# Row maxima of the differential heads by halves, one root for the head norm, Sqrt tables placed ahead, and two row scalings shared by two engines

## The chip, the cores and the metric

One Trainium2 chip; the same program runs on 8 of its cores, each with its own rows. Time is device microseconds of the slowest core. TensorE multiplies, VectorE (DVE) and ScalarE (ACT) do the element work, GpSimd (POOL) only issues transfers here, and SyncE (SP) issues the weight loads and the stores of the result.

## What is computed

Two layers of a streaming encoder on 512 prompt rows and 32 sample rows, D = 2048, all in float32. Cut to what matters here:

```python
h = rmsnorm(x, g) * (1 + scale) + shift          # scale, shift, gate = silu(c) @ w_ada + b_ada
# layer 0, part A: 8 differential heads; part B: 8 heads over a 512-wide latent
w   = softmax(q1 k1) - lam * softmax(q2 k2)      # chunk-causal mask
o_a = rmsnorm(w @ v, g_subln, 1e-5) * (1 - lam_init)
o_b = (softmax(ql ckv + qp kpe) @ ckv) @ w_uv
x   = x + gate0 * ((concat(o_a, o_b) * silu(z)) @ w_out)
# layer 1: pooled mixer
u, z = split(rmsnorm-modulated(x) @ w_in_pool)
x   = x + gate1 * ((group_map(mean(u) - u) * scale_pool * silu(z)) @ w_out_pool)
y   = rmsnorm(x, g_final)
```

## The kernel before, in words

Each core owns 74 rows plus 15 earlier ones (M = 89 rows) and streams all weights through on-chip memory in units of 128 x 1024 floats (512 KB). SP issues one load per unit in the order of the list `UNITS`; a unit goes to a slot of a ring (13 slots at first, 28 at the end), and SP waits on line 744 until the unit that had the slot before is used up. Units of the kind `vada` are used up by DVE (a matrix-vector product for the conditioning, two `scalar_tensor_tensor` per unit on line 1310, and a small memset on line 1313 that reports the slot free); all others by TensorE.

`build_schedule` writes out one list of steps, and every engine runs through this list in order and does its share of each step. So the place of a step in the list is its place in the queue of every engine that takes part.

In the attention stage there are 16 softmaxes: 0 to 7 are the differential heads (`dp`), 8 to 15 the latent ones (`mp`). The loop gives, per round i: `scores`, `most` and `exp` of softmax i (TensorE, DVE, ACT), a fill, `norm` of i (DVE), `weightsT` of i-1 (TensorE transposes into bank 4, ACT copies to `pt`), a fill, `values` of i-2 (for the latent heads in pairs, one half into bank 7 and one into bank 4), a fill. `fill` takes one item of `pending`, the `vada` units that are due, and one item of `later`. In `later` stand, once the last differential head has its values: `square_o`, then for each half a of the heads `subln` (a product with ones on TensorE and its eviction on DVE), `subln_root` (ACT), `subln_gate` (DVE: a reciprocal of 128x356 and two products), and two steps `subln_high` and `subln_low` for which no engine does anything; then the switch to one row bank and the rounds of the output projection. What is left of `later` after round 17 is emitted without anything between.

`most` of a differential head is one reduction over both score maps (89 x 1088) and one small product; ACT then does the two exponentials:

```python
mine.after(dve.tensor_reduce(t[:, 0:2], PS[0:M, 0:4, 0:HALF]..., AX.XY, ALU.max))
dve.tensor_scalar(t[:, 2:4], t[:, 0:2], -DIFF_SCALE, None, ALU.mult).then_inc(maxed, 1)
```

The scores of the next softmax wait until the exponentials have left the banks (`exped`).

After the attention come the output projection (`out`), the norm of the second layer (`norm1`, then `h1T` transposes), the projections `u`, `pg`, `grp`, `pout`, and `final`. In these, one round is four products of TensorE on four groups of columns at once. `sum` (DVE, lines 1495 and 1497) adds a gated chunk of 512 columns to `x`, `square_x` (ACT, line 1238) squares it, and `norm1` or `final` make the root (ACT, line 1243). ACT then scales `x` to `xn` in four chunks (line 1248) for `norm1`; DVE scales and multiplies by the norm weights `gfin_b` in four chunks for `final` (line 1511), and SP stores each chunk (line 756).

ACT's function tables are loaded by themselves, ahead of the first function that needs another set.

Of the kernel before, what the change touches and what calls it, by code (L numbers as in the profile page):

```python
# [90 lines left out]
class Softmax:  # L91


    def __init__(self, what, x, nth):
        self.what, self.x, self.nth = what, x, nth
        self.banks = 4 if what == "dp" else 2
        self.before_T, self.before_V, self.buffer, self.turned = None, None, None, None
        self.T, self.V, self.V_low = None, None, None
# [24 lines left out]
def build_schedule():  # L123
# [247 lines left out]
    def values(s):  # L371
        if s.what == "dp":
            s.V = lane("values", 7, soft=s)
        elif s.x % 2:
            pair = sm[s.nth - 1], s
            low, high = lane("values", 7, soft=s, part=0), lane("values", 4, soft=s, part=1)
            for f in pair:
                f.V_low, f.V = low, high
        elif s.x:
            unit("uv", s.x // 2 - 1)  # L380
            at = 3 * (HEADS + s.x - 2)
            for go in output[at:min(at + 6, 3 * (KT - STAGGER["out"]))]:
                later.insert(0, go)
        values_done[0] += 1
        if values_done[0] == HEADS:
            more_slots("keys")
            later.append(lambda: add("square_o"))
            for a in range(2):
                later.append(lambda a=a: lane("subln", 7, a=a))
                for kind in ("subln_root", "subln_gate", "subln_high", "subln_low"):  # L390
                    later.append(lambda a=a, kind=kind: add(kind, a=a))
            later.append(one_row_bank)
            later.extend(output[:3 * HEADS])
            later.reverse()
# [148 lines left out]
def program(nc, i, o):  # L543
    keep = ExitStack()
    with keep:
# [127 lines left out]
        x_gated = sem("x_gated"); x_new = sem("x_new"); x_sq = sem("x_sq"); n_var = sem("n_var"); n_std = sem("n_std"); n_ready = sem("n_ready")  # L673
        xn_ready = sem("xn_ready"); u_rows = sem("u_rows"); u_fourth = sem("u_fourth"); pg_rows = sem("pg_rows"); pg_fourth = sem("pg_fourth")
        pg_scaled = sem("pg_scaled"); y_rows = sem("y_rows")
        y_fin = sem("y_fin"); y_done = sem("y_done")
        dve_step = sem("dve_step"); act_step = sem("act_step")
# [58 lines left out]
        def _(sp):  # L736
# [17 lines left out]
            for j in range(4):  # L754
                sp.wait_ge(y_fin, j + 1)
                sp.dma_start(o["y"][:, COL * j:COL * j + COL], x[Y_AT:M, COL * j:COL * j + COL]).then_inc(y_done, 16)
            sp.wait_ge(y_done, 16 * 4)
# [64 lines left out]
        def _(pe):  # L822
# [50 lines left out]
            for s in STEPS:  # L873
# [217 lines left out]
                elif s.kind == "h1T":  # L1091
                    lane_open(s)
                    pe.wait_ge(xn_ready, s.j + 1)
                    turn4(PS[:, s.lane, :], xn[:, s.j * COL:(s.j + 1) * COL], M).then_inc(lane_done[s.lane], 1)
                elif s.kind == "pool":
                    lane_open(s)
                    pe.wait_ge(*((u_rows, s.g + 1) if s.g < 3 else (u_fourth, BLOCKS)))
                    if s.g == 0:
                        pe.wait_ge(late_in, 48)
                    for q in range(4):  # L1100
                        m = mm(PS[:, 4, q * M:(q + 1) * M], u[:, s.g * COL + q * P:s.g * COL + (q + 1) * P], pool_b[:, s.g, :], True, True)
                    m.then_inc(lane_done[4], 1)
                elif s.kind == "yT":
                    lane_open(s)
                    pe.wait_ge(y_rows, gated(0, s.g))
                    turn4(PS[:, s.lane, :], y_row[:, s.g * COL:(s.g + 1) * COL], M).then_inc(lane_done[s.lane], 1)

        @block.scalar
        def _(act):
# [7 lines left out]
            for s in STEPS:  # L1117
# [81 lines left out]
                elif s.kind == "exp":  # L1199
                    f = s.soft  # L1200
                    act.wait_ge(maxed, f.nth + 1)
                    if f.before_T is not None:
# [3 lines left out]
                    if f.what == "dp":  # L1206
                        for e in range(2):
                            ins = act.activation(halves(pd[0:M, f.buffer, e, 0:NK]), PS[0:M, 2 * e:2 * e + 2, 0:HALF], ACT.Exp,
                                                 bias=t[:, 2 + e:3 + e], scale=DIFF_SCALE, accum_out=t[:, 4 + e:5 + e])
# [21 lines left out]
                elif s.kind == "subln_root":  # L1231
                    act.wait_ge(so_var, s.a + 1)
                    rso = flat(pd[:, 0])[:, s.a * 4 * M:(s.a + 1) * 4 * M]
                    act.activation(rso, rso, ACT.Sqrt).then_inc(so_std, 1)
# [5 lines left out]
                elif s.kind in ("norm1", "final"):  # L1240
# [3 lines left out]
                    if layer == 0:  # L1244
                        act.wait_ge(n_ready, 1)
                        for j in range(4):
                            cs = slice(j * COL, (j + 1) * COL)
                            act.activation(xn[:, cs], x[:, cs], ACT.Copy, scale=ss[:, 0, 6:7]).then_inc(xn_ready, 1)
                elif s.kind == "u_out":
# [4 lines left out]
                elif s.kind == "pg_out":  # L1254
# [4 lines left out]
                    act.wait_ge(pg_fourth, BLOCKS)  # L1259
                    act.activation(pg[:, 3 * COL:4 * COL], pg[:, 3 * COL:4 * COL], ACT.Silu).then_inc(pg_rows, 1)  # L1260
                elif s.kind == "pool":
                    act.wait_ge(lane_done[4], s.use + 1)
# [7 lines left out]
        def _(dve):  # L1270
# [19 lines left out]
            for s in STEPS:  # L1290
# [145 lines left out]
                elif s.kind == "most":  # L1436
# [3 lines left out]
                    if f.what == "dp":  # L1440
                        mine.after(dve.tensor_reduce(t[:, 0:2], PS[0:M, 0:4, 0:HALF].rearrange("p (e a) r -> p e a r", e=2), AX.XY, ALU.max))  # L1441
                        dve.tensor_scalar(t[:, 2:4], t[:, 0:2], -DIFF_SCALE, None, ALU.mult).then_inc(maxed, 1)
                    else:
# [29 lines left out]
                elif s.kind == "subln_gate":  # L1473
                    rso = flat(pd[:, 0])[:, s.a * 4 * M:(s.a + 1) * 4 * M]
                    heads = slice(4 * s.a, 4 * s.a + 4)
                    dve.wait_ge(so_std, s.a + 1)
                    mine.after(dve.reciprocal(rso, rso))  # L1477
# [7 lines left out]
                elif s.kind == "sum":  # L1485
# [10 lines left out]
                    dve.wait_ge(x_gated, gated(layer, s.chunk))  # L1496
                    dve.tensor_tensor(x[:, cs], x[:, cs], stage[0:M, s.chunk % 2], ALU.add).then_inc(x_new, 1)
                elif s.kind in ("norm1", "final"):
                    layer = int(s.kind == "final")
# [6 lines left out]
                    if layer:  # L1506
                        dve.wait_ge(n_ready, 2)
                        dve.wait_ge(gfin_in, 16)
                        for j in range(4):
                            cs = slice(j * COL, (j + 1) * COL)  # L1510
                            dve.scalar_tensor_tensor(out=x[:, cs], in0=x[:, cs], scalar=ss[:, 1, 6:7], in1=gfin_b[:, cs],
                                                     op0=ALU.mult, op1=ALU.mult).then_inc(y_fin, 1)
                elif s.kind == "h1T":
# [198 lines left out]
```

## Time and profile before

| | |
|---|---|
| median of 2 runs | 882.89 us (882.32 to 883.45) |
| the profiled execution | 884.34 us |
| its span on the slowest core (core 0) | 882.8 us |
| spans of the other cores | 873.5 to 881.7 us |
| mean granted TensorE clock, cores 0 to 7 | 0.924 to 0.931 |
| busy on core 0: TensorE, DVE, ACT | 744.9, 459.0, 214.3 us |
| moved by DMA | 247.66 MB, mean 281 GB/s |

Times of rows are microseconds from the start of the span of core 0. A clock of 1.00 is 2.4 GHz, 0.50 is 1.2 GHz. A DMA share of 1.00 means that all 16 DMA engines were busy all the time.

### The profile page before, as it was taken

To read this page: it belongs to the slowest core of one execution; us is meant where nothing else is said; L and a number is where in the kernel's file an instruction comes from. 1 tells how busy PE (TensorE), PEld (TensorE's weight loads), DVE (VectorE), ACT (ScalarE), POOL (GpSimd) and SP (SyncE) were. 2 spreads that over 40 slices of the span, in tenths; PEclk is the share of its full clock that TensorE was granted. 3 is DMA by queue.
4 is the path that set the end of the run, shared out by engine and by line. 5 is a ranking of instruction groups with operands and counts; after the bars stand their busy time and mean duration, and the time that the engine had idled before them with its cause. 6 is when DMAs were issued, how large, how long until landed. Compare 5 with 4: busy or idle time off the path is not lost.

```text
span 882.8 us, 13694 instructions; the slowest of 8 cores (873.5 to 882.8 us)
## 1 busy us (share of the span) xinstructions
PE 744.9 (84%) x4722; PEld 468.2 (53%) x4722; DVE 459.0 (52%) x783; ACT 214.3 (24%) x348; POOL 24.1 (3%) x49
## 2 busy tenths in 40 slices
PE   0477797799799986999996869788999779999993
PEld 0125575587477765777763757566663323332330
DVE  3253324445686678877764876666550454002104
ACT  3121202322343435343411323222000220101101
POOL 2000000210000000000001000000000000000000
PEclk9977899899999998999997777899899979999997
DMA  8999999999999896999896976596599999999991
GB/s 211 340 326 327 320 298 319 306 330 220 275 333 312 256 279 200 319 293 320 267 309 186 315 228 206 182 274 221 147 319 331 330 290 330 335 316 332 330 336 48
DMA packets 68051, 247.66 MB, mean 281 GB/s; under 512 B 8504, under 2 KB 8580, under 8 KB 67032
## 3 DMA queue, kind: packets, MB, share of 16 engines
q1 hardware_dynamic: 64752, 235.12, 84.1%
q0 software_dynamic: 3232, 11.68, 4.9%
q8 instruction: 39, 0.64, 0.3%
q14 instruction: 28, 0.23, 0.1%
HBM read 244.93 MB, written 1.84 MB: 280 GB/s over the span
## 4 chain that ended last, share of the span: by engine, by line
PE 57%; DVE 14%; DMA 14%; issue 6%; ACT 4%; SPq 4%; DVEq 1%; ACTq 0%
PE banks L824 56%; DMA w_raw<-in_weights 14%; DVE vada L1310 6%; SPq L753 3%; DVE w_lo L1294 1%; ACT w_hi L1123 1%; PE banks L836 1%; DVE st L1441 1%; DVE stage L1495 1%; DVE xT L1363 1%; DVE pd L1477 1%; ACT h_hi L1183 0%; ACT banks L1158 0%; DVE st L1444 0%; DVE pd L1453 0%
## 5 line engine op out<-in xcount | busy, mean ns | idle before, releaser
L1310 DVE SCALAR_TENSOR_TENSOR vada<-w_raw,cond,vada 128x512 f32<-128x512 f32 x192 | 143.9, 750 | 14.5 <-DVE mod L1323 0.7
L1294 DVE TENSOR_TENSOR w_lo<-w_raw,w_hi 128x1024 fp32r<-128x1024 f32 x97 | 116.3, 1222 | 62.7 <-ACT w_hi L1123 61.9
L824 PE MATMUL banks<-h_hi,w_hi 128*128 128x512 f32 (+1 forms) x336 | 136.4, 406 | 9.0 <-DVE w_lo L1294 9.0
L1123 ACT ACTIVATE w_hi<-w_raw 128x1024 fp32r<-128x1024 f32 x97 | 100.9, 1056 | 150.0 <-PE banks L824 82.8
L824 PE MATMUL banks<-h_lo,w_hi 128*128 128x512 f32 (+1 forms) x336 | 134.0, 399 | 0.0
L824 PE MATMUL banks<-h_hi,w_lo 128*128 128x512 f32 (+1 forms) x336 | 133.8, 398 | 0.0
L824 PE MATMUL banks<-w_raw,cond 128*32 128x256 f32 x576 | 49.4, 466 | 52.1 <-DMA w_raw<-in_weights 37.8
L824 PEld LDWEIGHTS banks<-h_hi,w_hi 128*128 128x128 f32 (+1 forms) x336 | 64.3, 191 | 30.8 <-issue 16.0
L824 PEld LDWEIGHTS banks<-h_hi,w_lo 128*128 128x128 f32 (+1 forms) x336 | 64.1, 191 | 15.0
L824 PEld LDWEIGHTS banks<-h_lo,w_hi 128*128 128x128 f32 (+1 forms) x336 | 64.3, 191 | 14.1
L824 PEld LDWEIGHTS banks<-w_raw,cond 128*32 128x32 f32 x576 | 17.1, 122 | 77.7 <-issue 72.7
L824 PE MATMUL banks<-w_hi,h_hi 128*89 128x512 f32 x112 | 46.6, 416 | 13.8 <-DVE w_lo L1294 13.8
L824 PE MATMUL banks<-w_raw,h 128*32 128x512 f32 (+1 forms) x396 | 48.0, 621 | 1.0 <-DVE h L1517 1.0
L824 PE MATMUL banks<-w_lo,h_hi 128*89 128x512 f32 x112 | 45.2, 404 | 0.0
L824 PE MATMUL banks<-w_hi,h_lo 128*89 128x512 f32 x112 | 45.0, 402 | 0.0
L824 PE MATMUL banks<-ckvT,qlp 128*89 128x272 f32 x128 | 35.3, 423 | 5.7 <-ACT pm L1212 3.8
L1323 DVE TENSOR_TENSOR mod<-banks,c_biasT 128x4 f32<-128x4 f32 x24 | 3.9, 161 | 68.8 <-PE banks L824 68.4
L824 PE MATMUL banks<-pt,ckv_p 128*128 128x178 f32 x160 | 29.9, 350 | 7.6 <-ACT pt L1222 7.6
L1495 DVE TENSOR_TENSOR stage<-banks,gate_b 89x512 f32<-89x512 f32 (+2 forms) x12 | 8.3, 690 | 51.0 <-PE banks L824 50.5
L824 PEld LDWEIGHTS banks<-pt,ckv_p 128*128 128x128 f32 x160 | 28.5, 216 | 9.8 <-issue 9.8
L824 PEld LDWEIGHTS banks<-ckvT,qlp 128*89 128x89 f32 x128 | 20.9, 168 | 17.5 <-issue 10.0
L824 PEld LDWEIGHTS banks<-w_hi,h_hi 128*89 128x89 f32 x112 | 17.9, 160 | 22.9 <-issue 16.4
(236 smaller groups left out, 859.0 us busy)
## 6 DMA issues: line engine op xcount, KB each, us to landing
w_raw<-in_weights SPq DMA_DIRECT2D x353, 512.0 KB, 10.4
over_keys<-in_weights SPq DMA_DIRECT2D x54, 512.0 KB, 16.0
over_hi<-in_weights SPq DMA_DIRECT2D x32, 512.0 KB, 13.9
xT<-in_xT SPq DMA_DIRECT2D x4, 1024.0 KB, 14.1
v_p<-in_given_v POOLq DMA_DIRECT2D x5, 512.0 KB, 27.6
kT<-in_given_k POOLq DMA_DIRECT2D x4, 544.0 KB, 13.6
given_c<-in_given_c POOLq DMA_DIRECT2D x1, 1024.0 KB, 20.8
x<-in_x_rows POOLq DMA_DIRECT2D x1, 712.0 KB, 9.9
```

The lines of the kernel that those rows point to most:

```text
L753: sp.dma_start(place_of(s.slot), i["weights"][s.unit]).then_inc(raw_in[s.slot], 16)
L824: return pe.matmul(out, lhsT, rhs, start=start, stop=stop)
L836: m = pe.transpose(dst[0:width, q * n_rows:(q + 1) * n_rows], src[:, q * width:(q + 1) * width], c["ident"][0:n_rows, 0:n_rows])
L1123: act.activation(hi[:, w.high], raw[:, w.slot], ACT.Copy).then_inc(w_upper, 1)
L1294: dve.tensor_tensor(lo[:, w.slot], raw[:, w.slot], hi[:, w.high].bitcast(F32), ALU.subtract).then_inc(w_lower, 1)
L1310: dve.scalar_tensor_tensor(out=acc, in0=w, scalar=cond[:, k:k + 1], in1=acc, op0=ALU.mult, op1=ALU.add).then_inc(vada_sum, 1)
L1323: dve.tensor_tensor(mod[:, which, ks], PS[:, s.bank, 0:4], c["biasT"][:, which, ks], ALU.add).then_inc(free, 1)
L1363: dve.scalar_tensor_tensor(out=xT[:, k], in0=row_mask[:], scalar=mod[:, 0, k:k + 1], in1=xT[:, k], op0=ALU.mult, op1=ALU.add).then_inc(x_s ...
L1441: mine.after(dve.tensor_reduce(t[:, 0:2], PS[0:M, 0:4, 0:HALF].rearrange("p (e a) r -> p e a r", e=2), AX.XY, ALU.max))
L1477: mine.after(dve.reciprocal(rso, rso))
L1495: dve.tensor_tensor(stage[rows, s.chunk % 2], src, gate_b[rows, layer, cs], ALU.mult).then_inc(x_gated, 1)
```

## The change

Five edits.

1. `most` of a differential head does its two maps one after the other: two reductions of 89 x 544, each with its small product and its own count on `maxed`. The first exponential waits for the first count alone, the second for the second.
2. In `later`, both `subln` come first, then one `subln_root` over all 712 columns, then the two `subln_gate`. The steps that did nothing are dropped.
3. A Sqrt of one element on ACT is put into `load_x` (end of the attention) and at the end of `pg_out`, so that the table is fetched there.
4. `norm1`: ACT scales chunks 0 and 2 of `xn`, DVE chunks 1 and 3, each with a semaphore of its own.
5. `final`: as soon as a chunk of `x` is summed, DVE multiplies it by the norm weights into `gfin_b`. After the root, DVE scales chunks 0 and 2 and ACT chunks 1 and 3; the stores take them from `gfin_b`.

```diff
-            for a in range(2):
-                later.append(lambda a=a: lane("subln", 7, a=a))
-                for kind in ("subln_root", "subln_gate", "subln_high", "subln_low"):
-                    later.append(lambda a=a, kind=kind: add(kind, a=a))
+            later.append(lambda: lane("subln", 7, a=0))
+            later.append(lambda: lane("subln", 7, a=1))
+            later.append(lambda: add("subln_root"))
+            later.append(lambda: add("subln_gate", a=0))
+            later.append(lambda: add("subln_gate", a=1))
...
-                sp.wait_ge(y_fin, j + 1)
-                sp.dma_start(o["y"][...], x[Y_AT:M, ...]).then_inc(y_done, 16)
+                sp.wait_ge(y_fin[j], 1)
+                sp.dma_start(o["y"][...], gfin_b[Y_AT:M, ...]).then_inc(y_done, 16)
...
-                    act.wait_ge(maxed, f.nth + 1)
+                    act.wait_ge(maxed, f.maxed - (f.what == "dp"))
...
                         for e in range(2):
+                            if e:
+                                act.wait_ge(maxed, f.maxed)
...
-                    act.wait_ge(so_var, s.a + 1)
-                    rso = flat(pd[:, 0])[:, s.a * 4 * M:(s.a + 1) * 4 * M]
+                    act.wait_ge(so_var, 2)
+                    rso = flat(pd[:, 0])[:, 0:8 * M]
...
-                        for j in range(4):
+                        for j in (0, 2):
-                            act.activation(xn[:, cs], x[:, cs], ACT.Copy, scale=ss[:, 0, 6:7]).then_inc(xn_ready, 1)
+                            act.activation(xn[:, cs], x[:, cs], ACT.Copy, scale=ss[:, 0, 6:7]).then_inc(xn_ready[j], 1)
+                    else:
+                        act.wait_ge(x_final, 4)
+                        act.wait_ge(n_ready, 2)
+                        for j in (1, 3):
+                            act.activation(gfin_b[:, cs], gfin_b[:, cs], ACT.Copy, scale=ss[:, 1, 6:7]).then_inc(y_fin[j], 1)
+                elif s.kind == "load_x":
+                    act.activation(lam_w[0:1, 4:5], ones[0:1, 0:1], ACT.Sqrt)
...
+                    act.activation(lam_w[0:1, 4:5], ones[0:1, 0:1], ACT.Sqrt)      # end of pg_out
...
-                        mine.after(dve.tensor_reduce(t[:, 0:2], PS[0:M, 0:4, 0:HALF]..., AX.XY, ALU.max))
-                        dve.tensor_scalar(t[:, 2:4], t[:, 0:2], -DIFF_SCALE, None, ALU.mult).then_inc(maxed, 1)
+                        for e in range(2):
+                            mine.after(dve.tensor_reduce(t[:, e:e + 1], PS[0:M, 2 * e:2 * e + 2, 0:HALF], AX.XY, ALU.max))
+                            dve.tensor_scalar(t[:, 2 + e:3 + e], t[:, e:e + 1], -DIFF_SCALE, None, ALU.mult).then_inc(maxed, 1)
...
-                    dve.wait_ge(so_std, s.a + 1)
+                    dve.wait_ge(so_std, 1)
...
                     dve.tensor_tensor(x[:, cs], x[:, cs], stage[0:M, s.chunk % 2], ALU.add).then_inc(x_new, 1)
+                    if layer:
+                        dve.wait_ge(x_new, 4 + s.chunk + 1)
+                        if s.chunk == 0:
+                            dve.wait_ge(gfin_in, 16)
+                        dve.tensor_tensor(gfin_b[:, cs], x[:, cs], gfin_b[:, cs], ALU.mult).then_inc(x_final, 1)
...
-                        dve.wait_ge(gfin_in, 16)
-                        for j in range(4):
-                            dve.scalar_tensor_tensor(out=x[:, cs], in0=x[:, cs], scalar=ss[:, 1, 6:7], in1=gfin_b[:, cs], ...).then_inc(y_fin, 1)
+                        for j in (0, 2):
+                            dve.tensor_scalar(gfin_b[:, cs], gfin_b[:, cs], ss[:, 1, 6:7], None, ALU.mult).then_inc(y_fin[j], 1)
+                    else:
+                        dve.wait_ge(n_ready, 1)
+                        for j in (1, 3):
+                            dve.tensor_scalar(xn[:, cs], x[:, cs], ss[:, 0, 6:7], None, ALU.mult).then_inc(xn_ready[j], 1)
```

## Rows read from the trace of the kernel before

**Rows 1.** The page: span, DMA by 40 slices, shares of the last chain.

```profile
span 882.8 us, 13694 instructions; the slowest of 8 cores (873.5 to 882.8 us)
...
DMA  8999999999999896999896976596599999999991
...
PE 57%; DVE 14%; DMA 14%; issue 6%; ACT 4%; SPq 4%; DVEq 1%; ACTq 0%
```

**Rows 2.** Busy by stretch: length, PE, PEld, DVE, ACT, POOL, granted clock, DMA share, GB/s.

```profile
708.00:722.00 14.00, 10.45 (x68) 3.77 (x72) 6.67 (x20) 3.92 (x6) 1.43 (x3) 0.64 1.00 270
```

**Rows 3.** The same columns, a stretch late in the attention stage.

```profile
620.00:640.00 20.00, 20.00 (x116) 12.07 (x116) 10.65 (x24) 1.23 (x3) 0.00 (x0) 0.94 0.59 160
```

**Rows 4.** SP's waits from 590 to 640: total us, times, longest.

```profile
SPq L744 <- DVE lam_w L1313: 41.5, 11, 6.0
```

**Rows 5.** Timeline, softmax 1: start, busy, engine, line; in brackets idle before it.

```profile
484.55 1.29 DVE L1441 TENSOR_REDUCE st<-banks 89x2 f32<-89x1088 f32 x1
...
486.05 0.42 DVE L1281 TENSOR_TENSOR qpe<-banks,c_cosq 89x256 f32<-89x256 f32 x1
...
486.90 0.70 ACT L1208 ACTIVATE pd<-banks,st 89x544 f32<-89x544 f32 x1
...
487.50 0.20 ACT L1208 ACTIVATION_READ_ACCUMULATOR pd<-banks,st 89x1 f32 x1
```

**Rows 6.** Timeline, DVE at softmax 8, a latent one.

```profile
559.86 0.72 DVE L1444 TENSOR_REDUCE st<-banks 89x1 f32<-89x544 f32 x1 [3.73 <-PE banks L824]
...
560.86 1.60 DVE L1310 SCALAR_TENSOR_TENSOR vada<-w_raw,cond,vada 128x512 f32<-128x512 f32 x2
```

**Rows 7.** DVE's waits from 474 to 660: total us, times, longest.

```profile
DVE st L1441 <- PE banks L824: 9.8, 3, 4.5
```

**Rows 8.** Timeline around the two head-norm gates: DVE, ACT, then PE.

```profile
584.21 2.38 DVE L1477 RECIPROCAL pd<-pd 128x356 f32<-128x356 f32 x1
...
584.70 3.22 PE L824 MATMUL banks<-pt,ckv_p 128*128 128x178 f32 x20
...
587.84 0.71 DVE L1444 TENSOR_REDUCE st<-banks 89x1 f32<-89x544 f32 x1
...
588.94 1.28 ACT L1212 ACT_TABLE_LOAD   x1 [7.04 <-DVE st L1445]
...
591.71 4.91 PE L824 MATMUL banks<-pt,ckv_p 128*128 128x178 f32 x20 [3.80 <-ACT pt L1222]
...
616.89 5.96 PE L824 MATMUL banks<-pt,ckv_p 128*128 128x178 f32 x20 [3.84 <-ACT pt L1222]
```

**Rows 9.** Stretches again, the columns of rows 2, at lower clocks.

```profile
591.70:596.60 4.90, 4.89 (x21) 4.90 (x22) 1.94 (x5) 0.00 (x0) 0.00 (x0) 0.66 1.01 318
...
519.00:540.00 21.00, 18.50 (x89) 15.55 (x89) 11.63 (x24) 4.87 (x13) 0.54 (x1) 0.50 0.49 156
```

**Rows 10.** Timeline: prices of a scaling on DVE and on ACT.

```profile
476.27 0.49 DVE L1307 TENSOR_SCALAR vada<-w_raw,cond 128x512 f32<-128x512 f32 x1
...
709.73 2.56 ACT L1248 ACTIVATE pg<-x,ss 89x512 f32<-89x512 f32 x4 [0.35 <-DVE ss L1504]
```

**Rows 11.** Timeline, ACT after the two places of edit 3.

```profile
690.02 0.59 ACT L1168 ACTIVATE gate_b<-banks 89x512 f32<-89x512 f32 x1 [38.57 <-PE banks L824]
...
812.79 0.47 ACT L1266 ACTIVATE y<-banks 128x356 f32<-128x356 f32 x1 [3.59 <-PE banks L836]
```

**Rows 12.** Timeline of the end: DVE sum, ACT root, DVE scaling, SP stores.

```profile
870.10 0.69 DVE L1497 TENSOR_TENSOR x<-x,stage 89x512 f32<-89x512 f32 x1
...
875.16 1.28 ACT L1243 ACT_TABLE_LOAD   x1 [0.59 <-DVE ss L1502]
876.46 0.20 ACT L1243 ACTIVATE ss<-ss 89x1 f32<-89x1 f32 x1
...
877.45 2.73 DVE L1511 SCALAR_TENSOR_TENSOR x<-x,ss,gfin_b 89x512 f32<-89x512 f32 x4 [0.53 <-DVE ss L1504]
878.26 2.30 SPq L756 DMA_DIRECT2D out_y<-x  x4
```

More of the change, by code:

```diff
@@ L95, in __init__ @@
         self.what, self.x, self.nth = what, x, nth
-        self.banks = 4 if what == "dp" else 2
+        self.maxed = 2 * nth + 2 if what == "dp" else HEADS + nth + 1
         self.before_T, self.before_V, self.buffer, self.turned = None, None, None, None
@@ L673, in program @@
         x_gated = sem("x_gated"); x_new = sem("x_new"); x_sq = sem("x_sq"); n_var = sem("n_var"); n_std = sem("n_std"); n_ready = sem("n_ready")
-        xn_ready = sem("xn_ready"); u_rows = sem("u_rows"); u_fourth = sem("u_fourth"); pg_rows = sem("pg_rows"); pg_fourth = sem("pg_fourth")
+        xn_ready = [sem(f"xn_ready{j}") for j in range(4)]; x_final = sem("x_final"); u_rows = sem("u_rows"); u_fourth = sem("u_fourth"); pg_rows = sem("pg_rows"); pg_fourth = sem("pg_fourth")
         pg_scaled = sem("pg_scaled"); y_rows = sem("y_rows")
-        y_fin = sem("y_fin"); y_done = sem("y_done")
+        y_fin = [sem(f"y_fin{j}") for j in range(4)]; y_done = sem("y_done")
         dve_step = sem("dve_step"); act_step = sem("act_step")
@@ L754, in _ @@
             for j in range(4):
-                sp.wait_ge(y_fin, j + 1)
-                sp.dma_start(o["y"][:, COL * j:COL * j + COL], x[Y_AT:M, COL * j:COL * j + COL]).then_inc(y_done, 16)
+                sp.wait_ge(y_fin[j], 1)
+                sp.dma_start(o["y"][:, COL * j:COL * j + COL], gfin_b[Y_AT:M, COL * j:COL * j + COL]).then_inc(y_done, 16)
             sp.wait_ge(y_done, 16 * 4)
@@ L1092, in _ @@
                     lane_open(s)
-                    pe.wait_ge(xn_ready, s.j + 1)
+                    pe.wait_ge(xn_ready[s.j], 1)
                     turn4(PS[:, s.lane, :], xn[:, s.j * COL:(s.j + 1) * COL], M).then_inc(lane_done[s.lane], 1)
@@ L1245, in _ @@
                         act.wait_ge(n_ready, 1)
-                        for j in range(4):
+                        for j in (0, 2):
                             cs = slice(j * COL, (j + 1) * COL)
-                            act.activation(xn[:, cs], x[:, cs], ACT.Copy, scale=ss[:, 0, 6:7]).then_inc(xn_ready, 1)
+                            act.activation(xn[:, cs], x[:, cs], ACT.Copy, scale=ss[:, 0, 6:7]).then_inc(xn_ready[j], 1)
[3 more added lines that the diff above has]
+                        for j in (1, 3):
+                            cs = slice(j * COL, (j + 1) * COL)
+                            act.activation(gfin_b[:, cs], gfin_b[:, cs], ACT.Copy, scale=ss[:, 1, 6:7]).then_inc(y_fin[j], 1)
+                elif s.kind == "load_x":
+                    act.activation(lam_w[0:1, 4:5], ones[0:1, 0:1], ACT.Sqrt)
                 elif s.kind == "u_out":
@@ L1440, in _ @@
                     if f.what == "dp":
-                        mine.after(dve.tensor_reduce(t[:, 0:2], PS[0:M, 0:4, 0:HALF].rearrange("p (e a) r -> p e a r", e=2), AX.XY, ALU.max))
-                        dve.tensor_scalar(t[:, 2:4], t[:, 0:2], -DIFF_SCALE, None, ALU.mult).then_inc(maxed, 1)
+                        for e in range(2):
+                            mine.after(dve.tensor_reduce(t[:, e:e + 1], PS[0:M, 2 * e:2 * e + 2, 0:HALF], AX.XY, ALU.max))
+                            dve.tensor_scalar(t[:, 2 + e:3 + e], t[:, e:e + 1], -DIFF_SCALE, None, ALU.mult).then_inc(maxed, 1)
                     else:
@@ L1507, in _ @@
                         dve.wait_ge(n_ready, 2)
-                        dve.wait_ge(gfin_in, 16)
-                        for j in range(4):
+                        for j in (0, 2):
                             cs = slice(j * COL, (j + 1) * COL)
-                            dve.scalar_tensor_tensor(out=x[:, cs], in0=x[:, cs], scalar=ss[:, 1, 6:7], in1=gfin_b[:, cs],
-                                                     op0=ALU.mult, op1=ALU.mult).then_inc(y_fin, 1)
+                            dve.tensor_scalar(gfin_b[:, cs], gfin_b[:, cs], ss[:, 1, 6:7], None, ALU.mult).then_inc(y_fin[j], 1)
+                    else:
+                        dve.wait_ge(n_ready, 1)
+                        for j in (1, 3):
+                            cs = slice(j * COL, (j + 1) * COL)
+                            dve.tensor_scalar(xn[:, cs], x[:, cs], ss[:, 0, 6:7], None, ALU.mult).then_inc(xn_ready[j], 1)
                 elif s.kind == "h1T":
```

## The prediction

> **What bounds the kernel now.** I read the page first, then stretches, then SP's waits, and last the timelines at the edited steps. The page [rows 1] shows a chain that is 57% TensorE and only 14% DVE, 14% DMA and 4% ACT. That share hides two regimes, and the slices of the DMA engines separate them. In the ten slices from 640 to 861 (22 us each) DMA is at 90% or more [rows 1]; around the norm of the second layer, 708 to 722, TensorE stands still for a quarter of the time, but the DMA share is still 1.00 [rows 2]. There the stream of weights is the floor: what any engine saves in the middle only lets it wait for the same unit at an earlier time. In the attention stage it is the other way round. In the two slices ahead of 640 DMA has 6 and 5 tenths [rows 1], from 620 to 640 a share of 0.59 [rows 3], and SP waits 41.5 us of 50 for DVE to free slots of `vada` units [rows 4]. So a transfer starts there when an engine has got on, and time saved there moves the start of the saturated stream, and with it the end, one for one. The reader is to see that the place of an edit decides: attention (edits 1 and 2) counts in full, edit 4 counts for nothing, and the tail behind the last weight (edit 5) counts in full again.
>
> **Edit 1, maxima by halves.** Before, a differential head takes DVE from 484.55 to the next operation at 486.05, 1.50 us, and the second exponential with its accumulator ends at 487.70, 3.15 behind the start [rows 5]. A latent head has exactly the reduction that now comes twice, 89 x 544: 559.86 to the next operation at 560.86, 1.00 [rows 6]. Two of them are 2.00, so DVE has 0.50 more per head, 4.0 in all. The second exponential can start at about 2.00 + 0.15 (the 0.15 is a guess at the release, bounded by the 0.85 between 486.05 and 486.90 [rows 5]) and takes 0.80 (486.90 to 487.70), so it ends at 2.95 instead of 3.15: 0.20 earlier. The first one starts sooner, but the banks are given to the next scores only when both are through. Which of the two counts depends on who is late: DVE waited for the scores ahead of three of the eight reductions [rows 7]; in the other five DVE came straight from other work and is the late one. So 5 x 0.50 - 3 x 0.20 = +1.9 us. The bounds are -1.6 (8 x -0.20) and +4.0 (8 x 0.50). The new wait stands in ACT's queue between the two exponentials; behind it are the copies to `pt`, and for those TensorE waits, but both come after the second exponential anyway.
>
> **Edit 2, one root.** This is the large term. In the list before, the first gate (reciprocal 2.38 and two products, 584.21 until the next reduction at 587.84, 3.63) stands in DVE's queue right ahead of the maximum of softmax 11, although the TensorE work behind those scores began at 584.70 [rows 8]. Behind the maximum ACT has to fetch the exp table again (588.94, 1.28), since the root had taken it out, and only then come the exponential and the copy to `pt` that frees bank 4, for which the second half of the values waits: TensorE idles 3.80 and then takes 4.91 for 20 products that took 3.22 just before [rows 8]; in that stretch, right behind the idle time, the granted clock is 0.66, between its two levels of 1.2 and 2.4 GHz [rows 9]. The second gate does the same two rounds later: 3.84 idle and 5.96 for the 20 products. Both together cost 3.80 + 3.84 + (4.91 - 3.22) + (5.96 - 3.22) = 12.1 us.
>
> After the change I place the steps by counting fills. The second `subln` takes the place of the first root, the single root that of the first gate. The first gate takes the next `later` place, which is behind the maximum of softmax 11, and the second gate the one after, behind `norm` of 11. The maximum then starts when the scores are there, some 3 us earlier; one exp reload still follows. Two rounds later there is neither gate nor root nor reload. The price is DVE's: two gates in one round, 2 x 3.63 = 7.3 us, with a `vada` unit beside each. I count 0.5 for the second `subln` ahead of the scores, 0.8 for the idle time at the reload that stays, and 1.2 in which the copy that frees bank 4 stands behind the second gate. That is 12.1 - 2.5 = -9.6 us. Whether that is too much is the largest unknown: the least that must go is the pair of table loads, 2 x 1.28 = -2.6, the most is all 12.1.
>
> Five fills are freed, so the projection's rounds and their units move ahead by five places in TensorE's, SP's and DVE's lists. The rounds that were left for the end of the loop fill idle time now, which the 9.6 already uses; the `vada` units behind them are loaded some three units later, which the ring of 28 covers. If that cover were gone, DVE would wait for one load of 512 KB, about 1.9 us at 270 GB/s [rows 2]. POOL passes nothing. The root waits for both evictions, and behind it on ACT wait the next exponential and its copy; the second eviction is on DVE ahead of that same maximum, so it is not late. The second `subln` waits on TensorE for the eviction of the first, with the scores of 11 queued behind; that is the 0.5 above.
>
> **Edit 3, tables ahead.** At `load_x` ACT has idled 38.57 us before its next work, at the end of `pg_out` 3.59 [rows 11]; 1.28 and a tiny root fit into both. Nothing is charged; without that cover it would be 1.5 each.
>
> **Edit 4, norm of the second layer.** The first transposes come earlier by one load, 1.28, and the second chunk by one scaling of 0.6 (a fourth of 2.56 [rows 10]). The stream is saturated there, so 0; bounds 0 and -1.3, the latter if TensorE and not DMA sets the time behind it.
>
> **Edit 5, the tail.** Behind the last weight all is serial [rows 12]. The product with the norm weights for chunk 2 now stands ahead of the sum of chunk 3: one 89x512 operation, 0.69, and its gap, +0.8. That for chunk 3 runs beside ACT's square. The table load (875.16, 1.28) goes. The four scalings took 2.73; now DVE does two at 0.49 and ACT two in half of 2.56 [rows 10], 1.3 in parallel. The stores then no longer come at the pace of the scalings but at that of SP, so I take -1.2 and not -1.4. Sum +0.8 - 1.3 - 1.2 = -1.7; bounds -1.0 and -2.3 (the stores wholly at SP's pace, or the added product hidden).
>
> A row to weigh here: the load ends at 876.44 and the root starts at 876.46 [rows 12], so a switch shows 1.28 and nothing behind it. The Trainium skill (ScalarE: Activation LUTs, What ACT_TABLE_LOAD costs) puts a switch at 1.28 plus a drain of 1.38, 2.66 in all. By that page the tail would gain 1.4 more, and the sum below would be 10.8.
>
> **Sum.** +1.9 - 9.6 + 0 - 1.7 = -9.4 us. On the profiled execution's own 884.3 (span 882.8 and 1.5 around it) this is 874.9; on the median of the runs, 882.9, which is 1.4 lower, it is 873.5.
>
> **Rivals.** First, only the tail counts: two gates in one round make DVE as late as before, and edit 1 takes the rest, so the start of the saturated stream stays. For it speaks that SP waits for DVE there [rows 4] and that DVE gets 4 us more work; against it that the gates' own time does not grow and the reloads halve. 882.9 - 1.7 = 881.2.
>
> Second, slower: the longer DVE queue in the differential heads opens TensorE gaps that keep it at the lower clock. From 519 to 540 it ran 18.5 busy us at a granted 0.50, the 1.2 GHz level, after idling for DVE [rows 9]. A second such stretch would double what is about 9.3 us of work: +9.3, with +4.0 from all eight maxima, less the 2.6 of the loads and the 1.7 of the tail, 882.9 + 9.0 = 891.9. It decides from the point where DVE's 0.50 per head makes one more idle gap of about 3 us ahead of a long run of products. Against it: five heads that are late already make the gaps only longer by a half.
>
> Third, edit 4 counts as well, because TensorE has 57% of the chain [rows 1] and the stream might follow it: 873.5 - 1.3 = 872.2. Fourth, a switch costs more than its own row, by time in which ACT empties itself ahead of the load: ACT idled 0.59 there [rows 12], which bounds it, 873.5 - 0.6 = 872.9; against it, the wait for the variance explains that idle time too. By the Trainium skill (ScalarE: Activation LUTs, What ACT_TABLE_LOAD costs) it would be 1.4 and 872.1. Fifth, the change does not do what it says, with the roots' loads still at the roots: the tail keeps its 1.28, 874.8.
>
> **Chances.** Forecast 0.58, only the tail 0.18, slower 0.07, edit 4 counts 0.10, dearer switch 0.02, loads not moved 0.05. The bounds added up reach from -1.6 - 12.1 - 1.3 - 2.3 = -17.3 (865.6) to +4.0 - 2.6 - 1.0 = +0.4 (883.3); all at one end at once is unlikely, so 866 to 882 holds the forecast and every rival but the slower one. A measurement of this kernel can tell about 2% from no change, 17.7 us; below 865.2 only all good ends together would come, 0.04, above 900.5 only a slower case larger than I priced, 0.02, and 0.94 lie between.
>
> **What would show it.** Right: two reductions per differential head, about 2.0 apart from first to next operation; one Sqrt and one exp load between 575 and 625 instead of two and two; a TensorE gap of under 1.5 us in place of each 3.8; DMA saturated from about 632 instead of 640; no load at the final root and a last chunk of scaling within 1.4 of the reciprocal; the norm of the second layer 1 to 2 us shorter and the end not following it. Wrong: a new gap on TensorE behind the two gates as long as the old ones, most maxima of the differential heads later by more than the 1.9 in sum, or a DMA that runs dry behind 640.

## Result and the profile after

The changed kernel runs in 873.08 us (median of 7 runs, 871.75 to 873.83), the kernel before, in the same job, in 882.51 (6 runs, 882.02 to 883.45). The ratio is 0.9889 [0.9877, 0.9901], that is 9.8 us less [10.9 to 8.7]; forecast were 9.4. By the bound of 2% this is no change, but the interval excludes zero. The profiled execution took 873.11 us; its slowest core is core 1, of before it was core 0. Cores of one execution differ by 12 us, so a difference of one or two us between these two traces proves nothing; the timed runs below decide that.

The page of the kernel after, with the rows that answer to [rows 1]:

```profile
span 871.5 us, 13735 instructions; the slowest of 8 cores (859.7 to 871.5 us)
...
DMA  8999999999999886999795975588699999999991
...
PE 59%; DVE 14%; DMA 14%; issue 6%; ACT 4%; SPq 2%; DVEq 1%; ACTq 0%
```

The shares of the chain hardly tell the two kernels apart; the place of the gates does. The timeline there, answering to [rows 8] (start, busy, engine, line, operation; in brackets the idle time before it and what ended it):

```profile
581.48 0.84 PE L825 MATMUL banks<-stage,ones 128*128 128x356 f32 x2 [0.50 <-DVE pd L1483]
...
584.71 1.28 ACT L1237 ACT_TABLE_LOAD   x1 [3.04 <-DVE lam_w L1485]
...
587.01 0.72 DVE L1457 TENSOR_REDUCE st<-banks 89x1 f32<-89x544 f32 x1 [0.49 <-PE banks L825]
587.12 3.22 PE L825 MATMUL banks<-pt,ckv_p 128*128 128x178 f32 x20
...
588.11 1.28 ACT L1215 ACT_TABLE_LOAD   x1 [1.31 <-DVE st L1458]
...
589.82 2.38 DVE L1490 RECIPROCAL pd<-pd 128x356 f32<-128x356 f32 x1
...
590.89 3.26 PE L825 MATMUL banks<-pt,ckv_p 128*128 128x178 f32 x20 [0.55 <-ACT pt L1225]
...
595.66 2.38 DVE L1490 RECIPROCAL pd<-pd 128x356 f32<-128x356 f32 x1
...
600.49 0.57 PE L837 MATMUL banks<-c_ident,pm 89*128 89x89 f32 x5 [0.76 <-DVE ol L1478]
...
612.97 6.31 PE L825 MATMUL banks<-pt,ckv_p 128*128 128x178 f32 x40
```

One Sqrt load (L1237) and one exp load (L1215) are left of two and two. The maximum of softmax 11 (587.01) now waits for the scores and not for a gate, so the values behind it idle 0.55 us in place of 3.80 and take 3.26 in place of 4.91. Two rounds later the 40 products run in one piece, where before 3.84 of idle time stood between them. What the change pays is the 0.50 at the second `subln` and the 0.76 behind the second gate.

How that reaches the end is in the stretches (length, PE, PEld, DVE, ACT, POOL busy, granted clock, DMA share, GB/s). Before:

```profile
575.00:632.00 57.00, 49.06 (x265) 38.27 (x263) 35.40 (x72) 12.39 (x21) 0.00 (x0) 0.91 0.68 208
600.00:630.00 30.00, 26.16 (x143) 20.21 (x141) 16.69 (x33) 5.70 (x10) 0.00 (x0) 0.89 0.45 152
630.00:634.00 4.00, 4.00 (x35) 2.20 (x33) 3.32 (x9) 1.05 (x3) 0.00 (x0) 1.00 0.73 158
...
630.00:632.00 2.00, 2.00 (x19) 1.13 (x17) 1.68 (x4) 1.05 (x3) 0.00 (x0) 1.00 0.53 88
632.00:634.00 2.00, 2.00 (x19) 1.07 (x17) 1.64 (x6) 0.00 (x0) 0.00 (x0) 1.00 0.94 227
```

and after:

```profile
575.00:632.00 57.00, 55.18 (x332) 38.10 (x331) 39.58 (x81) 9.74 (x18) 0.00 (x0) 0.99 0.78 259
600.00:630.00 30.00, 29.51 (x199) 19.45 (x199) 17.80 (x41) 3.81 (x9) 0.00 (x0) 1.00 0.60 217
630.00:634.00 4.00, 4.00 (x24) 2.53 (x17) 3.54 (x7) 0.00 (x0) 0.00 (x0) 1.00 0.96 266
```

TensorE's idle time in the 57 us fell from 7.9 to 1.8, and its clock rose from 0.91 to 0.99. Busy time by clock gives an estimate of the work done: 49.06 x 0.91 = 44.6 and 55.18 x 0.99 = 54.6, 10.0 us more at the 2.4 GHz level. Slots come free earlier, and from 600 to 634 the DMA moves 30 x (217 - 152) + 4 x (266 - 158) = 2,380 us x GB/s, 2.4 MB more. At the 320 or so GB/s of the stretch from 640 to 860 (325 before, 315 after), those are 7.4 us of the stream, already through when it becomes the floor. The wider stretch gives more: 475 to 560, 560 to 600 and 600 to 640 have 253, 242 and 168 GB/s before and 247, 258 and 237 after, which by the same working is 9.0 us. SP's waits from 590 to 640 say the same: in all 29.3 us for DVE and 10.2 for TensorE, where the kernel before has 41.5 for DVE [rows 4] and 7.0 for TensorE, 9.0 more.

```profile
SPq L745 <- DVE lam_w L1325: 29.3, 11, 5.9
SPq L745 <- PE banks L825: 10.2, 2, 6.8
```

Differential heads after (softmax 0, then softmax 1; compare [rows 5]):

```profile
475.82 0.72 DVE L1454 TENSOR_REDUCE st<-banks 89x1 f32<-89x544 f32 x1 [2.40 <-PE banks L825]
...
477.71 0.49 DVE L1319 TENSOR_SCALAR vada<-w_raw,cond 128x512 f32<-128x512 f32 x1
...
485.08 0.72 DVE L1454 TENSOR_REDUCE st<-banks 89x1 f32<-89x544 f32 x1
485.91 0.15 DVE L1455 TENSOR_SCALAR st<-st 89x1 f32<-89x1 f32 x1
485.98 0.71 DVE L1454 TENSOR_REDUCE st<-banks 89x1 f32<-89x544 f32 x1
...
487.04 0.71 ACT L1211 ACTIVATE pd<-banks,st 89x544 f32<-89x544 f32 x1
...
487.65 0.19 ACT L1211 ACTIVATION_READ_ACCUMULATOR pd<-banks,st 89x1 f32 x1
```

In softmax 1 the second reduction starts 0.90 behind the first, not 1.00: it overlaps the small product of the first. The second exponential's accumulator ends at 487.84, 2.76 behind the start, against 3.15 before. From the first maximum to that of softmax 8 this core took 561.80 - 475.82 = 85.98, core 0 of before 559.86 - 474.70 = 85.16: 0.8 more, within what two cores differ by.

The end, answering to [rows 12]:

```profile
860.34 0.69 DVE L1510 TENSOR_TENSOR x<-x,stage 89x512 f32<-89x512 f32 x1
...
861.13 0.69 DVE L1515 TENSOR_TENSOR gfin_b<-x,gfin_b 89x512 f32<-89x512 f32 x1
...
865.97 0.15 DVE L1520 TENSOR_SCALAR ss<-ss 89x1 f32<-89x1 f32 x1
866.21 0.20 ACT L1246 ACTIVATE ss<-ss 89x1 f32<-89x1 f32 x1 [0.60 <-DVE ss L1520]
866.51 0.16 DVE L1522 RECIPROCAL ss<-ss 89x1 f32<-89x1 f32 x1 [0.40 <-ACT ss L1246]
866.77 1.33 ACT L1257 ACTIVATE gfin_b<-gfin_b,ss 89x512 f32<-89x512 f32 x2 [0.35 <-DVE ss L1522]
866.78 0.88 DVE L1528 TENSOR_SCALAR gfin_b<-gfin_b,ss 89x512 f32<-89x512 f32 x2
```

No load stands at the root, and the last scaling ends 1.43 behind the reciprocal's end. From the sum of chunk 2 to the end of the span it takes 871.5 - 860.3 = 11.2 us, where before it took 882.8 - 870.1 = 12.7: 1.5 less.

### The profile page after: what moved, and what is told of

It is laid out like the page before. It is cut to its first block, busy times and chain, and to the rows that moved or that the text cites. A ratio compares the mean times of both kernels' runs of the same rounds, so it can differ in the third digit from the quotient of the medians.

```text
span 871.5 us, 13735 instructions; the slowest of 8 cores (859.7 to 871.5 us)
## 1 busy us (share of the span) xinstructions
PE 740.0 (85%) x4722; PEld 461.6 (53%) x4722; DVE 462.1 (53%) x803; ACT 213.5 (24%) x347; POOL 24.3 (3%) x49
## 4 chain that ended last, share of the span: by engine, by line
PE 59%; DVE 14%; DMA 14%; issue 6%; ACT 4%; SPq 2%; DVEq 1%; ACTq 0%
PE banks L825 58%; DMA w_raw<-in_weights 14%; DVE vada L1322 5%; SPq L754 2%; DVE w_lo L1306 1%; PE banks L837 1%; ACT w_hi L1124 1%; DVE st L1454 1%; DVE stage L1508 1%; DVE xT L1375 1%; DVE pd L1490 1%; ACT h_hi L1184 0%; ACT banks L1159 0%; DVE pd L1466 0%; DVE ckv_p L1399 0%
## 5 line engine op out<-in xcount | busy, mean ns | idle before, releaser
L825 PE MATMUL banks<-over_keys,h 128*32 128x512 f32 (+1 forms) x240 | 29.5, 593 | 0.0
L825 PE MATMUL banks<-w_raw,y 128*32 128x512 f32 (+1 forms) x228 | 26.7, 595 | 1.6 <-DMA w_raw<-in_weights 1.4
## 6 DMA issues: line engine op xcount, KB each, us to landing
x<-in_x_rows POOLq DMA_DIRECT2D x1, 712.0 KB, 12.1
```

The lines of the kernel that those rows point to most:

```text
L825: return pe.matmul(out, lhsT, rhs, start=start, stop=stop)
```

## The experiments

Theory: the gain is edit 2's, because TensorE no longer stands still at the gates; the tail gives 1 to 2 us, edit 1 takes about as much, edit 4 nothing. Rivals: only the tail counts; the pairs of table loads alone make edit 2's gain; it comes from the rounds moved ahead; a switch costs more than its load; time saved at the second norm counts too. Microseconds are (ratio - 1) x 882.5.

**Each edit alone, on the kernel before.** Edit 1:

```diff
-  tensor_reduce(t[:, 0:2], both maps); tensor_scalar(t[:, 2:4], ...)    # one count
+  for e in range(2): tensor_reduce(t[:, e:e + 1], map e); tensor_scalar(t[:, 2 + e:3 + e], ...)
```

> The kernel before with edit 1 alone (maxima of the differential heads by halves). My step says +1.9 us, 884.4; the trace of the changed kernel, where the stretch from the first maximum to that of softmax 8 is 0.8 to 0.9 us longer than before, says +0.9. Rival A: all eight reductions are on the path, +4.0. Rival B: the earlier exponential wins in every head, -1.6.

Measured 1.0011 [0.9998, 1.0023], +1.0 us [-0.2, +2.0]. That is about half of the forecast, though the interval still holds the +1.9 and also nothing at all. Its trace can't say more: the slowest core went from the first maximum (474.26) to that of softmax 8 (558.42) in 84.16, 1.0 less than the 85.16 of before.

Edit 2:

```diff
-  subln a=0, root 0, gate 0, none, none, subln a=1, root 1, gate 1, none, none
+  subln a=0, subln a=1, root over 712 columns, gate 0, gate 1
```

> The kernel before with edit 2 alone (one root, gates behind it, empty steps dropped). My step says -9.6 us, 872.9, with DMA saturated about 9 us earlier. Rival (only the pair of table loads leaves the path, the gates cost what they did): -2.6, 879.9.

Measured 0.9911 [0.9891, 0.9932], -7.9 us [-9.6, -6.0]. That only the tail counts is refuted: without a change to the tail most of the gain is there.

Edits 3 and 4 for the norm of layer 2:

```diff
+  Sqrt of one element on ACT in load_x
-  for j in range(4): act.activation(xn[:, cs], x[:, cs], ACT.Copy, scale=...)
+  ACT: j in (0, 2);  DVE: tensor_scalar for j in (1, 3)
```

> The kernel before with edit 4 and the Sqrt table ahead of it (the half of edit 3 at the end of the attention). The stretch from the variance to the first transposes should be 1.3 us shorter. If the stream of weights is the floor behind it: 0, 882.5. Rival (TensorE sets the time there): -1.3, 881.2.

Measured 1.0000 [0.9984, 1.0016]. TensorE's wait for the first scaled chunk is 1.3 shorter than the 9.14 that TensorE idled in the kernel before (waited for: total us, times, longest), and the median does not follow:

```profile
PE banks L836 <- ACT pg L1248: 7.9, 1, 7.9
```

The interval, 1.4 either way, just holds the rival's -1.3; against the rival speaks the DMA, which keeps a share of 0.99 from 700 to 720 in this run too.

Edits 3 and 5 for the tail:

```diff
+  Sqrt of one element on ACT at the end of pg_out
+  after each sum of a chunk: tensor_tensor(gfin_b[:, cs], x[:, cs], gfin_b[:, cs], ALU.mult)
-  four scalar_tensor_tensor on DVE behind the root
+  DVE: tensor_scalar for chunks 0, 2;  ACT: activation with scale for chunks 1, 3
```

> The kernel before with edit 5 and the Sqrt table ahead of it (the other half of edit 3). My step says -1.7 us, 880.8: +0.8 for the product ahead of the last sum, -1.3 for the load, -1.2 for the scalings. Rival (the added product in the sum of chunk 2 costs as much as the scaling gives back): -0.5 or less gained, 882.0. If a switch of tables cost more than its row, -3.1.

Measured 0.9988 [0.9975, 1.0002], -1.1 us [-2.2, +0.2]; its trace shows 879.5 - 868.1 = 11.4 for the stretch that took 12.7, -1.3. The four single edits sum to 1.0 - 7.9 + 0 - 1.1 = -8.0, against -9.8 for the whole; the intervals allow both.

**What in edit 2 gives it.** The moved rounds: five empty steps behind the gates hold them where they were.

```diff
-  s0, s1, root, g0, g1
+  s0, s1, root, g0, g1, none, none, none, none, none
```

> The kernel before with edit 2, but five empty steps stand behind the second gate, so that the rounds of the output projection keep the places they had before. Edit 2 alone gave a ratio of 0.9911, -7.9 us. If the gain is in the gates' place and the table loads, and the five moved rounds only fill idle time: -6.5 or more, ratio about 0.9925. Rival (the five rounds of about 0.86 us, moved out of the end of the loop, are half of the gain): -3.6, 0.996.

Measured 0.9924 [0.9909, 0.9940], -6.7 us [-8.0, -5.3]. The rounds moved ahead are worth 1.2 of the 7.9, and the interval excludes the half that the rival gave them; they are not the cause.

One root, but the gates ahead of a maximum, as before:

```diff
-  s0, s1, root, g0, g1
+  s0, s1, root, none, none, g0, none, none, g1, none
```

> The kernel before with one root, the rounds held, and empty steps ahead of each gate, so that each gate stands right ahead of the next maximum, as before (now of softmax 12 and 13). One pair of table loads is saved, as in the run with the rounds held. If the place of the gates makes the two TensorE gaps: -2.6 at most, ratio 0.997 or higher, gaps of 2 to 3 us in both rounds. Rival (the table loads make the gaps): as the run with the rounds held, 0.9925.

Measured 0.9948 [0.9929, 0.9967], -4.6 us [-6.3, -2.9], between the two expectations. The trace tells why: the one pair of loads has gone to a round without a gate, so a gate alone makes the smaller gap, and a long one only at the second gate:

```profile
598.23 2.04 PE L830 MATMUL banks<-ckvT,qlp 128*89 128x272 f32 x8 [1.28 <-ACT pm L1218]
...
603.64 2.38 DVE L1483 RECIPROCAL pd<-pd 128x356 f32<-128x356 f32 x1
...
609.87 4.93 PE L830 MATMUL banks<-pt,ckv_p 128*128 128x178 f32 x20 [2.56 <-ACT pt L1228]
```

Behind the first gate TensorE idles 1.28, where the run with the rounds held has 1.10 ahead of the same products; the rest of that delay was filled. So one root in place of two is worth 4.6, the gates' place a further 6.7 - 4.6 = 2.1, the moved rounds 1.2; with intervals of some 1.5 either way on each run only the first of the three is clear of zero. Nor is the 4.6 the saved pair of loads alone: the pair that stays has also left the rounds of the gates, and the first gate stands ahead of the maximum of softmax 12 instead of 11. No run separates these.

The empty steps left out, the two roots kept:

```diff
-  for kind in ("subln_root", "subln_gate", "subln_high", "subln_low"):
+  for kind in ("subln_root", "subln_gate"):
```

> The kernel before with nothing but the four empty steps dropped: two roots, two pairs of loads, each gate ahead of a maximum, the rounds four fills earlier. My step says that both gaps stay and moved rounds fill some of the idle time: -1 to 0 us, ratio 0.999. Rival (the freed fills are the gain): -4 us, 0.9955.

Measured 0.9973 [0.9957, 0.9990], -2.4 us [-3.8, -0.9], more than I expected and less than the rival. Both gaps became one, since the second gate fell into a round that TensorE could fill:

```profile
587.30 8.34 PE L824 MATMUL banks<-pt,ckv_p 128*128 128x178 f32 x40 [5.96 <-DVE pd L1470]
```

It waits 5.96 and takes 8.34 for the 40 products that take 6.31 after the change: 8.0 us against 12.1 in the two gaps of [rows 8], 4.1 less, of which 2.4 show in the time.

**Better versions.** The change without edit 1:

```diff
-  two reductions of 89x544 for a differential head, two counts
+  one reduction of 89x1088 and one count, as before
```

> The changed kernel with the maxima of the differential heads whole again (edit 1 undone). Edit 1 alone cost a ratio of 1.0011, so this should be 0.9 us faster than the changed kernel: ratio 0.988 to the kernel before, against 0.989. My step said 1.9 us, ratio 0.9868. Rival (with the gates moved the earlier exponential is worth something): 0.990.

Measured 0.9877 [0.9858, 0.9896], -10.9 us. Taking edit 1 out gains about what adding it alone cost, 1.0, though neither interval excludes zero.

The same, and the second gate one step of the output later, behind the next maximum:

```diff
-  s0, s1, root, g0, g1, one_row_bank, output[:24]
+  s0, s1, root, g0, one_row_bank, output[:1], g1, output[1:24]
```

> The changed kernel with whole maxima, and the second gate one round later, behind the maximum of softmax 12 instead of behind norm of 11, with one round of the output projection between the gates. In the changed kernel the maximum of 12 starts 3.3 us after its scores are through, since both gates stand ahead of it on DVE. If DVE is the late one there: 2 to 3 us faster than with whole maxima alone (0.9877), ratio 0.985. Rival (TensorE has other work to fill that time, and the rounds only change places): 0.9877.

Measured 0.9866 [0.9851, 0.9880], -11.8 us, 1.0 faster than the version above, where 2 to 3 were expected. The maximum of softmax 12, which after the change had no idle time ahead of it (DVE was the late one), waits for the scores here:

```profile
598.60 0.72 DVE L1455 TENSOR_REDUCE st<-banks 89x1 f32<-89x544 f32 x1 [1.68 <-PE banks L826]
```

The mechanism is there; its 1 us cannot be told from the version without edit 1 by these intervals.

On top of that, the norm weights of chunk 2 multiplied together with its scaling:

```diff
-  if layer:
+  if layer and s.chunk != 2:     # early product with the norm weights
-  j = 2: tensor_scalar(gfin_b, gfin_b, ss)
+  j = 2: scalar_tensor_tensor(x, ss, gfin_b)
```

> The kernel with the gates apart, and chunk 2 multiplied by the norm weights together with its scaling (one operation of 0.69 at the end) instead of ahead of the sum of chunk 3. My step priced the early product at +0.8; the late one costs 0.69 in place of 0.44. So the stretch from the start of the addition of chunk 2 to the end of the span is 0.5 us shorter in the trace; the time, 0.06%, is within what these runs can tell. Rival (the stores set the pace, the stretch stays).

Measured 0.9867 [0.9851, 0.9883], 870.66 us; the time shows nothing, the trace does:

```profile
858.38 0.69 DVE L1508 TENSOR_TENSOR x<-x,stage 89x512 f32<-89x512 f32 x1
859.10 2.15 DVE L1506 TENSOR_TENSOR stage<-banks,gate_b 32x512 f32<-32x512 f32 x3
```

The evictions for chunk 3 follow the sum of chunk 2 directly, and from that sum to the end it takes 868.8 - 858.4 = 10.4, 0.8 less than after the change: the +0.8 that the prediction charged for this product. I had expected 0.5, because the late product takes longer than the scaling alone (0.74 for 0.49); but DVE ends its two operations at 865.17, before ACT ends its two scalings at 865.34, so nothing of that is seen.

**Does the place decide?** The same 5 us of work put on ACT, once at the norm of layer 2 and once at an exponential of the attention; nothing of the computation is changed, the added results are overwritten.

```diff
+  norm1: 7 x act.activation(stage[0:M, 0], x[:, 0:COL], ACT.Square)   # ahead of the scaling
```

> The changed kernel with seven more squares of 512 columns in a chain on ACT between the root of the second layer's norm and its scaling, about 5 us (time added, nothing that enters the result). If the stream of weights is the floor there: at most 1 us slower than the changed kernel, ratio 0.989 to 0.990. Rival (TensorE sets the time behind it): +5 us, 0.9946.

Measured 0.9923 [0.9910, 0.9935] against 0.9889 without it: +3.0 us. I had expected at most 1. The rows, first of the kernel after (TensorE's wait; the stretch from 700 to 720):

```profile
PE banks L837 <- ACT pg L1251: 7.9, 1, 7.9
...
700.00:720.00 20.00, 17.56 (x132) 5.75 (x136) 13.61 (x35) 1.54 (x3) 1.71 (x3) 0.77 1.01 299
```

then with the delay:

```profile
PE banks L837 <- ACT pg L1253: 12.9, 1, 12.9
...
700.00:720.00 20.00, 14.97 (x116) 5.26 (x120) 11.03 (x29) 4.07 (x7) 0.00 (x0) 0.75 0.89 245
```

The gap on TensorE grew by 5.0, and the DMA, at 1.01 without the delay, fell to 0.89. SP's waits from 690 to 720 (total us, times, longest), without the delay and with it, show that no slot was free any more: the longest wait for TensorE to free one grew by 4.9.

```profile
SPq L745 <- PE banks L825: 22.7, 10, 12.4
...
SPq L745 <- PE banks L825: 21.9, 7, 17.3
```

The DMA moved 20 x (299 - 245) = 1,080 us x GB/s less, 1.1 MB or 3.4 us of the stream at 320 GB/s. So the stream is the floor only as long as the ring has free slots.

```diff
+  exponential of softmax 13: 7 x act.activation(stage[0:M, 0], stage[0:M, 1], ACT.Copy)   # ahead of it
```

> The changed kernel with seven more copies of 512 columns in a chain on ACT ahead of the exponential of softmax 13, about 5 us, the same dose in the attention stage (time added, nothing that enters the result). If time in this stage counts one for one: +4 to +5 us, ratio 0.994. Rival (the stream or TensorE's other work hides it here as well): 0.989 to 0.990.

Measured 0.9896 [0.9878, 0.9914] against 0.9889: +0.6 us, where 4 to 5 were expected. ACT is late by its 4.96, but TensorE has other products meanwhile and idles 1.25:

```profile
608.62 4.96 ACT L1205 ACTIVATE stage<-stage 89x512 f32<-89x512 f32 x7 [6.60 <-DVE st L1461]
...
615.21 3.26 PE L825 MATMUL banks<-pt,ckv_p 128*128 128x178 f32 x20 [1.25 <-ACT pt L1228]
```

DVE, whose `vada` units free slots there, stood still for 5.99 behind ACT (0.94 without the delay), and even so the time hardly moved. Both doses came out against my rule. What the time follows in these two runs is TensorE's idle time and free slots, not the stage in which an engine is late.

## Why the prediction came out, and where its steps failed

**Total.** 873.5 against 873.1: right, but two of the terms and one rule behind them were off. By the single runs edit 2 gave 1.7 less than forecast and edit 1 cost 0.9 less; that two such misses partly offset each other is luck.

**Edit 1, term mis-sized.** The step "two of them are 2.00, so DVE has 0.50 more per head" is wrong on both sides. The two halves take 1.89 to the next operation (475.82 to 477.71 in the trace after), since the second reduction overlaps the small product of the first. And the 1.50 of softmax 1 was the shortest before: the other seven heads took 1.56 to 1.58, softmax 0 for one 1.57 (474.70 to 476.27 [rows 10]). That leaves about 0.3 for a late head, and the second exponential ends 0.39 earlier than before instead of 0.20. By the rule of the forecast 5 x 0.3 - 3 x 0.4 is +0.3 where +1.9 stood; the run alone gives +1.0, and its interval holds both. The number of late heads (five) was not tested, and whether the term has a sign at all is open.

**Edit 2, mechanism right.** The payments forecast as 0.5, 0.8 and 1.2 are 0.50, 0.55 and 0.76 in the trace. The term of -9.6 measured -7.9 [-9.6, -6.0] alone; in company, the whole less edits 1 and 5, it is -9.8 - 1.0 + 1.1 = -9.7. The runs can't say which is nearer. That the 9.6 "already uses" the rounds moved ahead fits: held back, they take 1.2 with them, which the two intervals do not tell from nothing. The way to the end was drawn too simply. The saturated stretch starts only about 2 us earlier: after the change at 630, before at 632, where the share goes from 0.53 to 0.94, and not at 640, as the prediction read from the slices. The larger part of the gain is the higher DMA share ahead of it, 0.60 for 0.45 from 600 to 630.

**Edit 3.** Neither place shows a cost: both loads stand where ACT had nothing to do, and the two single runs with them are not slower.

**Edit 4, term right, reason too wide.** It counts for nothing in the single run, as forecast, though the interval of 1.4 either way just holds the rival's -1.3. But "the stream of weights is the floor" was taken as a property of the stretch; the run with the delay shows its limit. With a TensorE gap of 7.9 the DMA stays at 1.01, with 12.9 it falls to 0.89. The kernel before, at 9.1, was still on the safe side. The companion rule, that time in the attention counts "one for one", failed for ACT at softmax 13: 5 us late cost 0.6.

**Edit 5, term about right.** Forecast -1.7; -1.5 in the trace, -1.1 [-2.2, +0.2] alone, an interval that does not exclude zero. The early product of chunk 2 costs the 0.8 that was charged, as the last version shows by leaving it out.

**Rivals.** Only the tail: refuted by edit 2 alone. Slower by a lower clock: no second slow stretch came; over the differential heads the granted clock is 0.73 after (475 to 562) and 0.74 before (475 to 560), and around the gates (587 to 602) it rose from 0.89 to 1.00. The gap of about 3 us that this rival asked for was set too high: the last section has shorter ones with a low clock behind them. Edit 4 counts: 0.0 alone, not excluded by the interval, and the saturated DMA there speaks against it. A dearer switch: with the load gone the root starts 0.09 behind the end of the variance (866.12 to 866.21), with it 1.38 (875.08, the end of the first line below, to 876.46 [rows 12]), a gain of 1.29. A switch in the middle of ACT's work says the same; the other three lines are from the kernel with the empty steps left out:

```profile
874.93 0.15 DVE L1502 TENSOR_SCALAR ss<-ss 89x1 f32<-89x1 f32 x1
...
586.82 0.53 ACT L1222 ACTIVATE pt<-banks 128x445 f32<-128x445 f32 x1
587.37 1.28 ACT L1234 ACT_TABLE_LOAD   x1
588.66 0.50 ACT L1234 ACTIVATE pd<-pd 128x356 f32<-128x356 f32 x1
```

From the end of one activation (587.35) to the start of the next it is 1.31. The Trainium skill (ScalarE: Activation LUTs, What ACT_TABLE_LOAD costs) has 2.66 for a switch, of which 1.38 is a drain; the trace does not agree, and the measurement decides. That the change doesn't do what it says: refuted by the loads in the timeline.

**What stays open.** Whether edit 2 is worth 8 or 10 us; how much of it is the saved pair of loads and how much that the other pair left the gates' rounds; whether the gates apart gain a microsecond; and whether edit 1 costs anything at all, since its interval begins at -0.2.

## What to carry over

Price an edit by the idle time that it gives to TensorE or takes from it, and by the free slots ahead of the transfers, not by the stage it is in: 5 us of delay cost 0.6 where other products were at hand, and 3.0 in a "saturated" stretch whose ring ran out of free slots. An off-path operation, a gate or a table load, belongs behind the maximum that the next exponential waits for, and operations that need another table belong together; one root in place of two and the gates behind the maximum, with the rounds that moved ahead, were worth 8 us. The best version here keeps the maximum in one piece and sets the gates a step apart: 0.9866 [0.9851, 0.9880], not told from 0.9877 without the second step.

## What the hardware showed beside that

The granted clock behind a gap of TensorE was dearer than the gap itself suggests. Behind 3.80 us of idle time 20 products took 4.91 at 0.66 [rows 8, 9]; behind 2.56, in the kernel with the gates ahead of the maximum, 4.93 at 0.65; behind 1.25 and 0.55 they took 3.26 at 1.00, the level of 2.4 GHz. So the gap of 2.56 cost 4.2 us and that of 1.25 only 1.25. A shorter gap can be followed by a low clock too: behind 2.13 in the kernel after, eight products that take 2.00 elsewhere (559.24) took 3.56 at 0.55, and behind 1.91 in the kernel before (553.28) 3.09 at 0.64. The stretches from which the first and the second of these come, the kernel with the gates ahead of the maximum and that with the late exponential, then the line of the gap of 2.13:

```profile
609.87:614.80 4.93, 4.93 (x24) 4.73 (x28) 2.18 (x5) 0.00 (x0) 0.00 (x0) 0.65 0.29 106
```

```profile
615.21:618.47 3.26, 3.26 (x24) 3.06 (x28) 2.18 (x5) 0.00 (x0) 0.00 (x0) 1.00 0.03 13
...
555.22 3.56 PE L825 MATMUL banks<-ckvT,qlp 128*89 128x272 f32 x8 [2.13 <-ACT oT L1228]
```
